# Moving operands of 512 columns in tiles of their own: rows of 2048 bytes, both parts at one address modulo 2048

**Profiler page.** One profiled execution on the slowest core, in us unless ns is written; L12 is line 12 of the kernel. 1 busy time (PEld: TensorE's weight loads), 2 busy tenths in 40 slices (PEclk: granted clock), 3 DMA queues, 4 the chain that ended last, 5 costly groups with the idle time before them and its releaser, 6 DMA issues.

```text
span 3583.7 us, 49689 instructions
## 1 busy us (share of the span) xinstructions
PE 3461.9 (97%) x19988; PEld 2979.5 (83%) x19988; DVE 2380.1 (66%) x3005; ACT 993.4 (28%) x1716; POOL 2041.3 (57%) x1100
## 2 busy tenths in 40 slices
PE   7999899999999999999999999999999999999997
PEld 7899789999999879977877788777887875788886
DVE  6787898877732678788878853486336765743435
ACT  4406542312110340654232110111014444322201
POOL 4355334656766545533666766676665552566664
PEclk9999999999999999999999999999999999999999
DMA  3122111222322312211223433243335441222332
GB/s 136 62 88 81 48 48 65 83 89 95 125 89 100 112 65 89 83 53 54 88 83 107 143 129 100 96 146 126 100 107 193 153 148 64 78 94 94 105 100 71
DMA packets 96898, 348.29 MB, mean 97 GB/s; under 512 B 10848, under 2 KB 13152, under 8 KB 93664
## 3 DMA queue, kind: packets, MB, share of 16 engines
q1 hardware_dynamic: 80064, 289.44, 24.3%
q10 hardware_dynamic: 16672, 56.70, 4.2%
HBM read 322.32 MB, written 23.79 MB: 97 GB/s over the span
## 4 chain that ended last, share of the span: by engine, by line
PE 77%; DVE 16%; ACT 3%; issue 2%; DMA 0%; ACTq 0%; POOL 0%; DVEq 0%; POOLq 0%
PE acc L498 23%; PE acc L499 23%; PE acc L501 23%; DVE cu L2061 3%; PE acc L760 1%; DVE ptmp L2261 1%; PE aux L812 1%; PE acc L841 1%; PE aux L687 1%; DVE mtmp L1849 1%; PE aux L667 1%; DVE fpr L1795 1%; DVE pcp L2261 1%; PE aux L731 1%; DVE alo L1797 1%
## 5 line engine op out<-in xcount | busy, mean ns | idle before, releaser
L471 POOL TENSOR_SCALAR whi<-raw 128x1024 fp32r<-128x1024 f32 x548 | 623.4, 1138 | 1468.6 <-PE acc L501 1447.6
L473 POOL TENSOR_TENSOR wlo<-raw,whi 128x1024 fp32r<-128x1024 f32 x548 | 1417.9, 2587 | 45.7
L498 PE MATMUL acc<-nhi,whi 128*128 128x512 f32 (+1 forms) x2776 | 951.2, 351 | 31.7 <-DVE nlo L1755 14.1
L499 PE MATMUL acc<-nlo,whi 128*128 128x512 f32 (+1 forms) x2776 | 943.8, 349 | 0.0
L501 PE MATMUL acc<-nhi,wlo 128*128 128x512 f32 (+1 forms) x2776 | 865.6, 347 | 0.0
L498 PEld LDWEIGHTS acc<-nhi,whi 128*128 128x128 f32 x2776 | 523.9, 189 | 117.9 <-issue 23.1
L499 PEld LDWEIGHTS acc<-nlo,whi 128*128 128x128 f32 x2776 | 522.9, 188 | 69.0
L498 PE MATMUL acc<-bhi,whi 128*128 128x264 f32 (+1 forms) x1864 | 554.8, 314 | 13.8 <-ACT tqg L1125 5.7
L501 PEld LDWEIGHTS acc<-nhi,wlo 128*128 128x128 f32 x2776 | 485.1, 189 | 67.7
L499 PE MATMUL acc<-blo,whi 128*128 128x264 f32 (+1 forms) x1864 | 541.0, 307 | 0.0
L501 PE MATMUL acc<-bhi,wlo 128*128 128x264 f32 (+1 forms) x1864 | 446.4, 306 | 0.0
(11 more groups left out here) (380 smaller groups left out, 4785.6 us busy)
## 6 DMA issues: line engine op xcount, KB each, us to landing
raw<-in_w SPq DMA_DIRECT2D x548, 512.0 KB, 3.3
kept_cp<-pcp ACTq DMA_DIRECT2D x4, 1280.0 KB, 6.5
cp<-kept_cp ACTq DMA_DIRECT2D x4, 1280.0 KB, 10.0
kept_ap<-pap ACTq DMA_DIRECT2D x4, 1024.0 KB, 4.0
kept_cs<-pcs ACTq DMA_DIRECT2D x4, 1024.0 KB, 6.4
ap__145<-kept_ap ACTq DMA_DIRECT2D x4, 1024.0 KB, 6.9
cs__156<-kept_cs ACTq DMA_DIRECT2D x4, 1024.0 KB, 6.6
merge_gates<-gout ACTq DMA_DIRECT2D x16, 256.0 KB, 2.8
```

The source lines that it names most:

```text
L471: pool.tensor_scalar(hi, w, 1.0, 0.0, ALU.mult, ALU.add).then_inc(sem("w_hi"), 1)
L473: pool.tensor_tensor(lo, w, hi.bitcast(F32), ALU.subtract).then_inc(sem("w_split"), 1)
L498: pe.matmul(acc[s][:, f, 0:TH], hi, xh[:, f * TH:(f + 1) * TH], start=a, stop=False)
L499: pe.matmul(acc[s][:, f, 0:TH], hi, xl[:, f * TH:(f + 1) * TH], start=False, stop=False)
```

**Old kernel.**

- median of 3 runs: 3585.5 us (3582.64 to 3585.7)
- span of the profiled execution: 3583.7 us, within the three runs; the page gives no other time for it
- TensorE busy: 3461.9 us (97%), 19988 matmuls
- VectorE busy: 2380.1 us (66%)
- GpSimd busy: 2041.3 us (57%)
- ScalarE busy: 993.4 us (28%)
- mean granted TensorE clock: 0.989
- moved by DMA: 348.29 MB, 97 GB/s

**Reference program.**

```
n = rms_norm(h, mix_norm_g[l])
proj = einsum("btd,de->bte", n, w_in[l])
...
merged = (g_attn * einsum("bte,ed->btd", attn, w_o_attn[l])
          + g_rnn * einsum("bte,ed->btd", rnn, w_o_rnn[l])
          + g_conv * einsum("bte,ed->btd", cnv, w_o_conv[l]))
h = h + einsum("btd,de->bte", merged, w_out[l])
f = rms_norm(h, ffn_norm_g[l])
a = silu(einsum("btd,df->btf", f, w_ffn_gate[l])) * einsum("btd,df->btf", f, w_ffn_up[l])
h = h + einsum("btf,fd->btd", a, w_ffn_down[l])
...
h = h + 0.5 * swiglu(rms_norm_2(h, ffn1_norm[i]), ffn1_w_gate[i], ffn1_w_up[i], ffn1_w_down[i])
...
h = h + (p[i] @ ple_w_proj[i]) * jax.nn.sigmoid(rms_norm_2(h, ple_norm[i]) @ ple_w_gate[i])
```

**Patch.** Six new names for places in the same memory: nhi_s and nlo_s over nhi and nlo, ahi_s and alo_s over ahi and alo, ghi_s and glo_s over ghi and glo. Each has rows of 512 columns, 2048 bytes, and the two parts of a pair start at the same address modulo 2048: nhi_s and nlo_s at 1312, ahi_s, alo_s, ghi_s and glo_s at 800. Four helpers choose the old tiles where T is 528 and the new ones where it is 512, and every writer (ScalarE, VectorE) and reader (`R` on TensorE) goes through them or names the new tiles. bhi/blo stay, and so does the fourth tile of vki1, which reads 512 of 528 normed columns. No instruction, wait or semaphore is added, removed or moved.

```diff
         nhi = fixed("nhi", [P, KD, T1], F32R)
         nlo = fixed("nlo", [P, KD, T1], F32R)
+        nhi_s = nc.alloc_sbuf_tensor_at("nhi_s", [P, KD, SEQ], F32R, offset=place[0] - 2 * KD * ROW)
+        nlo_s = nc.alloc_sbuf_tensor_at("nlo_s", [P, KD, SEQ], F32R, offset=place[0] - 2 * KD * ROW + KD * SEQ * 4)
...
         ghi, _ = at("ghi", [P, KD, T1], area1, F32R)
+        ghi_s, _ = at("ghi_s", [P, KD, SEQ], area1 + 512, F32R)
+        glo_s, _ = at("glo_s", [P, KD, SEQ], 0, F32R)
...
         ahi, o = at("ahi", [P, KF, T1], o, F32R)
         alo, o = at("alo", [P, KF, T1], o, F32R)
+        ahi_s, o_s = at("ahi_s", [P, KF, SEQ], 0, F32R)
+        alo_s, o_s = at("alo_s", [P, KF, SEQ], o_s, F32R)
+        assert o_s <= o
...
+        def normed_parts(T):
+
+            return (nhi, nlo) if T == T1 else (nhi_s, nlo_s)
+
+        def ffn_parts(T):
+
+            return (ahi, alo) if T == T1 else (ahi_s, alo_s)
+
+        def branch_parts(l):
+
+            return (nhi[:, :, LO[l]:], nlo[:, :, LO[l]:]) if LT[l] == T1 else (nhi_s, nlo_s)
+
+        def merge_parts(l):
+
+            return (ghi[:, :, LO[l]:], glo[:, :, LO[l]:]) if LT[l] == T1 else (ghi_s, glo_s)
...
             def ffn(i, up, down, T):
-                tile(AT[up], 0, R(nhi, nlo, T), T, each=("norm_lo", splits(i)))
+                tile(AT[up], 0, R(*normed_parts(T), T), T, each=("norm_lo", splits(i)))
...
-                        tile(AT[down], j, R(ahi, alo, T), T, nk=KF, m=m, step=2)
+                        tile(AT[down], j, R(*ffn_parts(T), T), T, nk=KF, m=m, step=2)
...
-                    rhs = R(nhi, nlo, T, o) if t % 2 else R(bhi, blo, T, o)
+                    rhs = R(*branch_parts(l), T) if t % 2 else R(bhi, blo, T, o)
...
-                        tile(AT[name], 0, R(nhi, nlo, S), S)
+                        tile(AT[name], 0, R(nhi_s, nlo_s, S), S)
...
-                merges = R(ghi, glo, T, LO[l])
+                merges = R(*merge_parts(l), T)
...
-                act.activation(nhi[:, j, 0:T], ftmp[:, j % 2, 0:T], ACT.Copy).then_inc(sem("norm_hi"), 1)
+                act.activation(normed_parts(T)[0][:, j, 0:T], ftmp[:, j % 2, 0:T], ACT.Copy).then_inc(sem("norm_hi"), 1)
...
-                        pair(m, ahi[:, m:m + 1], alo[:, m:m + 1], ssm_work if m in PREP_PAIRS[f] else iter(()))
+                        pair(m, his[:, m:m + 1], los[:, m:m + 1], ssm_work if m in PREP_PAIRS[f] else iter(()))
```

More of the change, by code:

```diff
@@ L560, in ffn @@
             def ffn(i, up, down, T):
-                tile(AT[up], 0, R(nhi, nlo, T), T, each=("norm_lo", splits(i)))
+                tile(AT[up], 0, R(*normed_parts(T), T), T, each=("norm_lo", splits(i)))
                 sumsq(i)
-                tile(AT[up], 1, R(nhi, nlo, T), T)
+                tile(AT[up], 1, R(*normed_parts(T), T), T)
                 with pe.Fori(1, KF) as m:
                     for j in range(2):
-                        tile(AT[up], j, R(nhi, nlo, T), T, m=m, step=2)
+                        tile(AT[up], j, R(*normed_parts(T), T), T, m=m, step=2)
                 for j in range(2):
-                    tile(AT[down], j, R(ahi, alo, T), T, nk=KF, each=("ff_lo", FFI[up] * KF + 1) if j == 0 else None)
+                    tile(AT[down], j, R(*ffn_parts(T), T), T, nk=KF, each=("ff_lo", FFI[up] * KF + 1) if j == 0 else None)
                 with pe.Fori(1, KD // 2) as m:
                     for j in range(2):
-                        tile(AT[down], j, R(ahi, alo, T), T, nk=KF, m=m, step=2)
+                        tile(AT[down], j, R(*ffn_parts(T), T), T, nk=KF, m=m, step=2)
             def first_tile(ph):
@@ L919, in ssm @@
                         turn_powers(0, (0, 1))
-                    tile(AT["sin2"], i, R(nhi, nlo, S), S, each=("norm_lo", splits(5)) if i == 0 else None)
+                    tile(AT["sin2"], i, R(nhi_s, nlo_s, S), S, each=("norm_lo", splits(5)) if i == 0 else None)
                     if i == 0:
@@ L927, in ssm @@
                     if r == 0:
-                        tile(AT[to_states[0]], 0, R(nhi, nlo, S), S, each=("norm_lo", splits(5) + KD))
+                        tile(AT[to_states[0]], 0, R(nhi_s, nlo_s, S), S, each=("norm_lo", splits(5) + KD))
                     else:
@@ L961, in _ @@
                 mix(l)
-                T, mine, branch = LT[l], R(bhi, blo, LT[l], LO[l]), R(nhi, nlo, LT[l], LO[l])
+                T, mine, branch = LT[l], R(bhi, blo, LT[l], LO[l]), R(*branch_parts(l), LT[l])
                 ph = AT[f"mg_att{l}"]
@@ L1005, in _ @@
             pe.wait_ge(sem("p_lo"), 2)
-            tile(AT["ple_gate0"], 0, R(nhi, nlo, S), S, each=("norm_lo", splits(7)))
+            tile(AT["ple_gate0"], 0, R(nhi_s, nlo_s, S), S, each=("norm_lo", splits(7)))
             sumsq(7)
@@ L1018, in _ @@
                 for i in range(1, 5) if half == 0 else range(5, KD):
-                    tile(AT[f"ple_gate{i}"], 0, R(nhi, nlo, S), S)
+                    tile(AT[f"ple_gate{i}"], 0, R(nhi_s, nlo_s, S), S)
             sumsq(8)
@@ L1574, in normed_high @@
                     act.wait_ge(sem("norm_scaled"), splits(5) + KD + j + 1)
-                    act.activation(nhi[:, j, 0:S], ftmp2[:, j % 2], ACT.Copy).then_inc(sem("norm_hi"), 1)
+                    act.activation(nhi_s[:, j, :], ftmp2[:, j % 2], ACT.Copy).then_inc(sem("norm_hi"), 1)
                 ph = AT["sin2"]
@@ L1754, in low @@
                 dve.wait_ge(sem("norm_hi"), splits(i) + j + 1)
[L1755 removed]
+                hi, lo = normed_parts(T)
+                dve.tensor_tensor(lo[:, j, 0:T], ftmp[:, j % 2, 0:T], hi[:, j, 0:T].bitcast(F32), ALU.subtract)\
                    .then_inc(sem("norm_lo"), 1)
@@ L1801, in ffn @@
                     with dve.Fori(0, KF) as m:
-                        pair(m, ahi[:, bass.ds(m, 1)], alo[:, bass.ds(m, 1)], iter(()))
+                        pair(m, his[:, bass.ds(m, 1)], los[:, bass.ds(m, 1)], iter(()))
                 else:
@@ L2424, in normed_low @@
                     dve.wait_ge(sem("norm_hi"), splits(5) + KD + j + 1)
-                    dve.tensor_tensor(nlo[:, j, 0:S], ftmp2[:, j % 2], nhi[:, j, 0:S].bitcast(F32), ALU.subtract)\
+                    dve.tensor_tensor(nlo_s[:, j, :], ftmp2[:, j % 2], nhi_s[:, j, :].bitcast(F32), ALU.subtract)\
                        .then_inc(sem("norm_lo"), 1)
```

26 lines of the change are left out of this document (16 added, 10 removed).

**Predicted.** TensorE's matmul pace was taken as the bound wherever VectorE doesn't set it. Savings of 5.1 (up3), 7.1 (downs), 5.8 (up1, up2) and 5.3 (rest) sum to 23.3 us, giving 3562 us, range 3554 to 3571.

**Effect.** The kernel now needs 0.62% less time.

The change takes 3563.86 us (median of 4 runs, 3561.09 to 3567.74) where the kernel before, run beside it, takes 3585.6 (4 runs, 3582.64 to 3587.58): ratio 0.9938, 95% interval 0.9926 to 0.9949. The forecast was 3562, range 3554 to 3571. The profiled execution took 3565.33 us, its span 3563.4.

What follows compares the result with a forecast made beforehand.

Steps and rivals of the forecast that it cites:

- The price per matmul: 512-column matmuls where TensorE sets the pace: 231.7 (nhi, ghi) or 231.2 ns (ahi) to 226.7, saving 5.0 or 4.5 each.
- Up3: Last feed-forward's up part, where nothing else takes over: 1022 matmuls at 5.0 ns, 5.1 us saved.
- the downs: The three feed-forward down parts, where VectorE has slack: 1584 matmuls at 4.5 ns, 7.1 us saved.
- up1 and up2: Up parts that also prepare state-space tables: only TensorE-led stretches gain, 1166 matmuls at 5.0 ns, 5.8 us saved.
- faster matmuls only wait longer for an accumulator, behind fpr: up1 and up2 where VectorE leads: no gain there; 4.3 us more if that lead didn't bind.
- The rest: 1728 other matmuls, in the last block, layer 1's mg_rnn, mg_att, conv_out and out, and ple: together 5.3 us saved.
- The chains conv_out (from 1801 us on), out1 and ple: Long chains in conv_out, out and ple: about 510 matmuls at 5.0 ns, 2.6 us saved.
- mg_rnn and mg_att: Layer 1: mg_att's tiles, alternating with bhi/blo tiles, save 0.6 us; mg_rnn's, in parts of 12, nothing.
- the broken chains of the last block: 768 matmuls broken some 25 times: 520 at 5.0 ns, 2.6 us, less 0.5 where ScalarE or a norm leads.
- Writers at nothing: ScalarE's and VectorE's writes of the new rows cost zero; alo 10% slower would cost 2.2 us in two long stretches.
- The rival that the address has no price: The 5 ns belong to something else of those stages; time unchanged, 3585.5 us; chance 0.05.
- The rival of a bad step: New rows settle at a lasting step above 231.7 ns; at 0.24 us, 54 us more, 3639; chance 0.03.

Runs made afterwards that it cites:

- e2: The change with only ahi_s/alo_s kept, all else back on the old tiles: 3577.62 us (10 runs), ratio 0.9979 to the kernel before.
- e3: The change with only ahi/alo put back on the old tiles: 3571.0 us (5 runs), ratio 0.9962 to the kernel before.
- the second profile: The change itself, unaltered, profiled again in the last experiment: median 3562.94 us (4 runs), ratio 0.9935 to the kernel before.
- e9: The change with the third kept_ap store on another semaphore, VectorE waiting a pair later, ScalarE not at all: 3562.78 us, ratio 0.9941 to the kernel before.
- e6: The change plus bhi/blo in rows of 2304 bytes from 224 modulo 256, three raw weight slots instead of four: 3562.54 us, one execution.
- e7: The change plus bhi/blo in rows of 2304 bytes from 32 modulo 256, three raw weight slots instead of four: 3559.57 us, one execution.
- e10: The change with the edits of e9 and e6 together: 3559.14 us (4 runs), ratio 0.9934 to the kernel before.
- e11: The change with the edits of e9 and e7 together: 3562.22 us (4 runs), ratio 0.9939 to the kernel before.
- e8: The change with only starts moved: nhi_s, nlo_s, ahi_s, alo_s to 0 modulo 256, ghi_s, glo_s to 64: 3591.78 us, ratio 1.0026 to before.

**Why the prediction was right, and where its reasons were not.**

1. **The price per matmul**, 231.7 or 231.2 to 226.7 ns: as predicted. Up3 gave 5.14 us for 5.1, the downs 7.19 for 7.1; e2 and e3 show the two apart.
2. **up1 and up2**: 4.03 us (3.23 in the second profile) for 5.8. The step that failed is "faster matmuls only wait longer for an accumulator, behind fpr": it took VectorE's lead as the only other bound and named nothing that is late next. Late next was a store that both writers wait for, 1.7 us of TensorE's time; its wait stood in the trace of before, on VectorE, with 1.23 us. GpSimd's split of the weights came next, with 1.0 us more than before. e9 takes the store's wait away, and up1 + up2 give 4.43 + 2.36 = 6.8 us, the forecast and a little more; 0.85 of that are the shorter pauses near 1948 and 1961. In up2 the change also met the lower clock: granted 0.72 from 2318 to 2324, with seven starts 0.43 us apart (the 1.2 GHz level), behind a pause of 2.43 us between two starts; the kernel before has a pause of 2.24 there and 1.00 behind it. In e3, e6 and e7, whose traces have no such stretch in up2, the stage is 3.1 us shorter than before and not 2.4; in e10 and e11, which have none either but wait 2 us for fpr there, it is 2.0.
3. **The rest**: 6.1 us for 5.3, partly by luck. The chains conv_out (from 1801 us on), out1 and ple give 2.27 + 0.85 + 0.84 = 4.0 where they were put at 2.6; mg_rnn and mg_att 1.5 for 0.6; the broken chains of the last block 0.5 for 2.1, in a stretch that moves by as much on its own (in e2, whose edit leaves it as before, it is 1.3 us shorter). Errors of both signs nearly cancel. The 192 matmuls of conv_out alone are 2.49 us shorter, and at 5.0 ns each they give 1.0. The other 1.5 is the clock. Before, then the change's conv_out, then the stretch ahead of it in the change (columns as in the earlier trace rows):

```profile
1842.00:1848.00 6.00, 5.77 (x18) 4.60 (x19) 2.60 (x1) 0.67 (x2) 2.05 (x1) 0.72 0.29 87
```

```profile
1842.00:1848.00 6.00, 5.04 (x22) 4.20 (x23) 3.89 (x3) 1.39 (x3) 2.70 (x1) 1.00 0.25 92
1821.00:1826.00 5.00, 4.93 (x15) 3.94 (x16) 2.39 (x2) 3.24 (x5) 2.22 (x1) 0.66 0.30 102
```

Before, eight of conv_out's starts lie some 0.43 us apart instead of 0.23, after TensorE had idled for 2.39 us. The change has the same pause, 2.42 us, and no such starts behind it; its stretch at the lower level lies ahead of conv_out, on bhi/blo. The prediction counted matmuls at one clock throughout, and had no term for this. Why the stretch moved isn't shown.

4. **Writers at nothing**: alo_s takes 1749 ns, not 10% more. That mean mixes durations from 0.7 to 2.1 us, before and after (the median in up1 and up2 is 2.1 in both), and says little of the rows.
5. **The rival that the address has no price** fell by the change itself, and by e8. The Trainium skill's page "TensorE: Matmul & The Clock Gate", section "Wait — 56ns, not 53.3ns?", would have every pace here alike at 215.7 ns; the trace disagrees, with 226.7 to 238.1 at one clock and one shape.
6. **The rival of a bad step** was argued away by a wrong likeness. The prediction read mhi, attn and phi as good because rows are 2048 bytes and parts equal, and gave 0.03 to a lasting bad step, since starts at 800 and 1568 do as well as each other. They are one start, 32 modulo 256, and 1312 shares it, by luck: nhi_s lies where nhi lay. e8 has everything that the prediction named as the cause and is slower than before: up3 and the down parts run at 233.3 ns, the lasting bad step of that rival. So 3562 came out right because the trial stretches had the same start as the new tiles; the forecast was sound as a reading of like cases, its cause was named one level too high.

What stays open: whether 32 counts by itself or against another address. The weight tiles whi and wlo, read by every one of these matmuls, start at 32 modulo 256 too, and no run gave them another start. Why the landing of kept_ap went from 4.0 to 6.1 us wasn't tried either; it goes with the new nhi tiles (4.0 in e2, 5.9 in e3).

**What to carry to other kernels.**

When two tensors of one shape show different start-to-start distances in one trace, write down the whole address of each (start and row length, modulo 256 here), and change one of them at a time before naming the cause. Take the pace from the first and last start of a stretch, never from the mean duration. And where a stage gets faster, list every wait of the engines that feed it, those that cost nothing today included: a store that lands just in time is the next bound.

**What was not expected.**

- The start of the moving operand modulo 256 sets the pace of 512-column matmuls between 226.7 and 238.1 ns, with the weights at 32 and a granted clock of 1.00, and four bytes matter (28, 32, 36: 230.6, 226.7, 238.1).
- One address can have two paces: at 16, 233.3 ns and after a pause 236.7.
- At 264 columns the effect is there but smaller: 121.1 ns where the two halves of a row start at 224 and 0 modulo 256 (e6), 122.2 where they start at 32 and 64 (e7).
